# Attention logits as two single-pass products of high and low parts, with x loaded a second time

## What was changed

qa and ka become fp32r and hold high parts, and qb and kb are new, in the memory of x. Before, one fp32 matmul gave the logits of a step; now two fp32r matmuls do, each of at least 256 columns. With q = qh + ql and k = kh + kl, the first has qh twice in its 128 rows against kh and kl, the second ql and the gate rows against kh and constants. The low parts are made by VectorE out of PSUM; the second places of qh and kh are filled by two DMAs per q or k unit, which ScalarE issues after its copies. The cumulated gates are split too, so a pair of heads has eight one-row DMAs in place of four. Since qb and kb overwrite x, x is loaded again while the merge units stream.

```diff
+        qb = sb("qb", [P, 2, 2, T], F32R, low_rows)
+        kb = sb("kb", [P, 2, 2, T], F32R, low_rows)
+        low_rows.close()
         x = sb("x", [P, DC, T], F32)
...
+                for i in range(DC // 2):
+                    if n == U_MERGE + RAW + 3 + 2 * i:
+                        if i == 0:
+                            sp.wait_ge(logits_ready, 2 * TT * PAIRS)
+                        load_x(i)
...
-                        pe.wait_ge(aug_in[pair % 2], 64 * (pair // 2 + 1))
+                        pe.wait_ge(aug_in[pair % 2], 192 * (pair // 2 + 1))
...
-                    nc.tensor.matmul(psum[3 + g % 2][:, 0:(qi + 1) * P], qa[rows(e), pair % 2, e, qi * P:(qi + 1) * P],
-                                     ka[rows(e), pair % 2, e, 0:(qi + 1) * P], start=True, stop=True).then_inc(logits_ready, 1)
+                    wide = max(2, qi + 1) * P
+                    bank, queries = psum[3 + g % 2][:, 0:wide], slice(qi * P, (qi + 1) * P)
+                    nc.tensor.matmul(bank, qa[:, pair % 2, e, queries], ka[:, pair % 2, e, 0:wide], start=True, stop=False)
+                    nc.tensor.matmul(bank, qb[rows(e), pair % 2, e, queries], kb[rows(e), pair % 2, e, 0:wide],
+                                     start=False, stop=True).then_inc(logits_ready, 1)
...
-                for e, (rq, rk) in enumerate(((HD, HD + 1), (0, 1))):
+                for e, row in enumerate((HD, 0)):
                     h = 2 * pair + e
-                    act.dma_start(qa[rq:rq + 1, pair % 2, e, :], cum[h:h + 1, :]).then_inc(aug_in[pair % 2], 16)
-                    act.dma_start(ka[rk:rk + 1, pair % 2, e, :], ncum[h:h + 1, :]).then_inc(aug_in[pair % 2], 16)
+                    for k, part in enumerate((cum_h, cum_l)):
+                        q_row, k_row = row + k, row + 2 + k
+                        act.dma_start(qb[q_row:q_row + 1, pair % 2, e, :].bitcast(F32), part[h:h + 1, :].bitcast(F32)).then_inc(aug_in[pair % 2], 16)
+                        act.dma_start(kb[k_row:k_row + 1, pair % 2, e, :].bitcast(F32), part[h:h + 1, :].bitcast(F32)).then_inc(aug_in[pair % 2], 16)
...
                     last = nc.scalar.activation(dst[r, pair % 2, e, :], psum[m % 3][r, :], ACT.Copy, scale=scale)
                 last.then_inc(mix_act, 1)
+                act.wait_ge(mix_act, by_act(m) + 1)
+                for e in range(2):
+                    r = own_rows(e)
+                    other = qa[own_rows(1 - e), pair % 2, e, :] if kind == "q" else kb[r, pair % 2, e, :]
+                    act.dma_start(other.bitcast(F32), dst[r, pair % 2, e, :].bitcast(F32)).then_inc(aug_in[pair % 2], 16)
...
+                if kind in "qk":
+                    dve.wait_ge(mix_act, by_act(m) + 1)
+                    slot = (m + 3) // 5 % 2
+                    for e in range(2):
+                        r, across = own_rows(e), own_rows(1 - e)
+                        if kind == "q":
+                            last = nc.vector.scalar_tensor_tensor(out=qb[r, slot, e, :], in0=psum[m % 3][r, :], scalar=HD ** -0.5,
+                                                                  in1=qa[r, slot, e, :].bitcast(F32), op0=ALU.mult, op1=ALU.subtract)
+                        else:
+                            last = nc.vector.tensor_tensor(ka[across, slot, e, :], psum[m % 3][r, :],
+                                                           ka[r, slot, e, :].bitcast(F32), ALU.subtract)
+                    last.then_inc(mix_dve, 1)
+                    return
...
+                if dc % 2 == 0:
+                    dve.wait_ge(x_in[dc // 2], 32)
```

More of the change, by code:

```diff
@@ L198, in sem @@
             return ctx.enter_context(nc.semaphore(name))
+        low_rows = ExitStack()
+        qb = sb("qb", [P, 2, 2, T], F32R, low_rows)
+        kb = sb("kb", [P, 2, 2, T], F32R, low_rows)
+        low_rows.close()
         x = sb("x", [P, DC, T], F32)
@@ L230, in peer_block_kernel @@
         v_sb = sb("v_sb", [P, TT, CW], F32, att)
-        qa = sb("qa", [P, 2, 2, T], F32, att)
-        ka = sb("ka", [P, 2, 2, T], F32, att)
+        qa = sb("qa", [P, 2, 2, T], F32R, att)
+        ka = sb("ka", [P, 2, 2, T], F32R, att)
         probs = [sq[:, 0, :], sq[:, 1, :], rstd[:]]
@@ L246, in peer_block_kernel @@
         logf = sb("logf", [P, TT, HEADS], F32, att)
-        cum = sb("cum", [HEADS, T], F32, att)
-        ncum = sb("ncum", [HEADS, T], F32, att)
-        f_row = ncum
+        cum_h = sb("cum_h", [HEADS, T], F32R, att)
+        logits_f = ExitStack()
+        f_row = sb("f_row", [HEADS, T], F32, logits_f)
+        logits_f.close()
+        cum_l = sb("cum_l", [HEADS, T], F32R, att)
         convw = sb("convw", [P, TAPS, CC], F32, att)
@@ L457, in by_dve, with last_of, own_rows @@
         def by_dve(m):
-            return sum(k in "xB" for k in MIX[:m])
+            return sum(k in "xBqk" for k in MIX[:m])
+        def last_of(kind, m):
+            return max(k for k in range(m) if MIX[k] == kind)
+        def own_rows(e):
+            return slice(HD * e, HD * (e + 1))
         def wait_mix_out(eng, m):
-            if MIX[m] in "qkC":
+            if MIX[m] == "C":
                 eng.wait_ge(mix_act, by_act(m) + 1)
@@ L754, in rows @@
             def rows(e):
-                return slice(0, HD + 2) if e == 0 else slice(0, P)
+                return slice(0, HD + 4) if e == 0 else slice(0, P)
             def transposes(g):
@@ L1196, in mix_out @@
                     if pair >= 1:
-                        act.wait_ge(mix_dve, 2 * pair - 1)
+                        act.wait_ge(mix_dve, by_dve(last_of("x", m)) + 1)
                     nc.scalar.activation(c_in, psum[m % 3][:], ACT.Copy).then_inc(mix_act, 1)
@@ L1206, in mix_out @@
                 for e in range(2):
-                    r = slice(HD * e, HD * (e + 1))
+                    r = own_rows(e)
                     last = nc.scalar.activation(dst[r, pair % 2, e, :], psum[m % 3][r, :], ACT.Copy, scale=scale)
                 last.then_inc(mix_act, 1)
+                act.wait_ge(mix_act, by_act(m) + 1)
+                for e in range(2):
+                    r = own_rows(e)
+                    other = qa[own_rows(1 - e), pair % 2, e, :] if kind == "q" else kb[r, pair % 2, e, :]
+                    act.dma_start(other.bitcast(F32), dst[r, pair % 2, e, :].bitcast(F32)).then_inc(aug_in[pair % 2], 16)
             mix_out(0)
@@ L1607, in _ @@
             norm(0)
[L1609 to L1613, removed]
+            link(nc.vector.memset(qb[0:HD, :, 1, :].bitcast(F32), 0.0))
+            link(nc.vector.memset(kb[0:HD, :, 1, :].bitcast(F32), 0.0))
+            nc.vector.memset(qb[0:4, :, 1, :].bitcast(F32), -1.0)
+            nc.vector.memset(kb[0:2, :, 1, :].bitcast(F32), 1.0)
+            nc.vector.memset(qb[HD:HD + 4, :, 0, :].bitcast(F32), -1.0)
             nc.vector.memset(z[:, 0:TAPS - 1], 0.0)
-            link(nc.vector.memset(ka[HD:HD + 2, :, 0, :], 1.0))
+            link(nc.vector.memset(kb[HD:HD + 2, :, 0, :].bitcast(F32), 1.0))
             nc.vector.memset(nmax[:], 0.0).then_inc(rows_ready, 1)
@@ L1627, in _ @@
             nc.vector.tensor_tensor(logf[:], fz, fa[:], ALU.subtract).then_inc(logf_ready, 1)
-            dve.wait_ge(cum_ready, 1)
-            nc.vector.tensor_copy(cum[:], psum[5][0:HEADS, :]).then_inc(cum_out, 1)
-            nc.vector.tensor_scalar(ncum[:], psum[5][0:HEADS, :], -1.0, None, ALU.mult).then_inc(cum_out, 1)
             def mix_out(m):
@@ L1648, in mix_out @@
                 link(nc.vector.tensor_tensor(conv_l[:, pair, :], cv, conv_h[:, pair, :].bitcast(F32), ALU.subtract))
+            mix_out(0)
+            dve.wait_ge(cum_ready, 1)
+            nc.vector.tensor_copy(cum_h[:], psum[5][0:HEADS, :]).then_inc(cum_out, 1)
+            dve.wait_ge(cum_out, 1)
+            nc.vector.tensor_tensor(cum_l[:], psum[5][0:HEADS, :], cum_h[:].bitcast(F32), ALU.subtract).then_inc(cum_out, 1)
+            mix_out(1)
             def head_done(head):
@@ L1663, in _ @@
                         mu = 2 + k // DC
-                        if k % DC == DC - 1 and MIX[mu] in "xB":
+                        if k % DC == DC - 1 and MIX[mu] != "C":
                             mix_out(mu)
```

## The program it belongs to

```python
def forgetting_attention(q, k, v, f_logit):          # 8 heads of 64, 512 tokens, blocks of 128 queries
    log_f = jax.nn.log_sigmoid(f_logit.astype(jnp.float32))
    c = jnp.cumsum(log_f, axis=1).transpose(0, 2, 1)
...
        logits = (jnp.einsum('bhqd,bhkd->bhqk', qi, kt).astype(jnp.float32) * scale
                  + cqi[..., :, None] - c[:, :, None, :])
        logits = jnp.where(mask, logits, -jnp.inf)
        w = jax.nn.softmax(logits, axis=-1)
        return jnp.einsum('bhqk,bhkd->bhqd', w.astype(vt.dtype), vt)
...
h = rmsnorm(x, g_mix[i])
...
x = x + merged @ w_out[i]
```

## Where the time went without the edit

| | before |
|---|---|
| median of 3 runs | 1738.66 us (1738.19 to 1739.62) |
| the profiled execution | 1738.69 us, span in the trace 1737.0 us |
| chain of waits that ended last | TensorE 99% of the span |
| granted TensorE clock | full speed over the whole span |
| TensorE busy, 58 to 200 us (attention) | 141.95 of 142 us |
| VectorE busy, same stretch | 91.25 of 142 us |
| ScalarE busy, same stretch | 60.86 of 142 us |
| logits matmuls (L793) | 64 records (two to a step), 57.3 to 190.9 us |

### One profiled run, no edit

The page is one execution under the profiler, slowest core; times in us unless marked ns, Lnnn a source line. Parts: engine busy times, 40 slices in busy tenths (PEclk is TensorE's granted clock), DMA queues, the critical chain, the costliest instruction groups (busy, mean ns, idle before and its releaser), DMA issues.

```text
span 1737.0 us, 25566 instructions
## 1 busy us (share of the span) xinstructions
PE 1731.1 (100%) x9296; PEld 1493.5 (86%) x9296; DVE 1325.7 (76%) x2373; ACT 714.1 (41%) x1099; POOL 946.2 (54%) x743
## 2 busy tenths in 40 slices
PE   9999999999999999999999999999999999999998
PEld 7788888888888888899999999888888888888887
DVE  6466512458799999999999998456898888888874
ACT  7444322443332222243343343444444444444464
POOL 6332344434347777777777777336665766563200
PEclk9999999999999999999999999999999999999999
DMA  5312122338764444155444445669999999999821
GB/s 212 106 62 74 61 99 96 118 139 330 251 242 157 150 154 146 61 165 165 158 160 157 158 155 173 245 209 328 369 376 378 362 374 375 380 365 375 299 85 49
DMA packets 155741, 361.21 MB, mean 208 GB/s; under 512 B 32096, under 2 KB 73056, under 8 KB 155488
## 3 DMA queue, kind: packets, MB, share of 16 engines
q1 hardware_dynamic: 101136, 257.47, 42.4%
q0 software_dynamic: 34816, 67.41, 10.9%
q10 hardware_dynamic: 19664, 34.70, 5.4%
HBM read 298.44 MB, written 61.01 MB: 207 GB/s over the span
## 4 chain that ended last, share of the span: by engine, by line
PE 99%; ACT 0%; DVE 0%; DMA 0%; issue 0%; ACTq 0%; DVEq 0%; POOL 0%; POOLq 0%
PE pair L657 18%; PE pair L655 18%; PE pair L656 18%; PE pair L893 18%; PE pair L917 7%; PE pair L916 7%; PE pair L915 7%; PE pair L708 1%; PE pair L773 1%; PE pair L793 1%; PE pair L857 1%; PE pair L764 1%; PE pair L716 0%; PE pair L1000 0%; PE pair L903 0%; DMA ka<-ncum 0%
## 5 line engine op out<-in xcount | busy, mean ns | idle before, releaser
L609 POOL DMA_INDIRECT gates<-gate_val,gate_at x384 | 446.2, 1162 | 152.2 <-issue 113.1
L579 POOL TENSOR_TENSOR wl<-raw,wh 128x1024 fp32r<-128x1024 f32 x85 | 205.6, 2425 | 295.1 <-ACT wh L1103 284.3
L1103 ACT ACTIVATE wh<-raw 128x1024 fp32r<-128x1024 f32 x266 | 279.4, 1055 | 115.2 <-PE pair L657 98.3
L655 PE MATMUL pair<-wh,act_h 128*128 128x512 f32 x768 | 298.9, 389 | 0.0
L657 PE MATMUL pair<-wh,act_l 128*128 128x512 f32 x768 | 298.8, 389 | 0.0
L656 PE MATMUL pair<-wl,act_h 128*128 128x512 f32 x768 | 298.8, 389 | 0.0
L1714 DVE TENSOR_TENSOR wl<-raw,wh 128x1024 fp32r<-128x1024 f32 x182 | 221.2, 1219 | 42.3 <-ACT wh L1103 41.7
L628 POOL DMA_INDIRECT picked<-score_dram,score_at x128 | 150.3, 1174 | 168.9 <-PE pair L657 109.0
L655 PE MATMUL pair<-hh,wh 128*128 128x512 f32 x456 | 182.2, 400 | 0.0
L657 PE MATMUL pair<-hh,wl 128*128 128x512 f32 x456 | 178.2, 391 | 0.0
L635 POOL DMA_INDIRECT rows<-stream,row_at x128 | 140.2, 1096 | 69.3 <-PE pair L657 34.6
(11 more groups left out here) (295 smaller groups left out, 3501.6 us busy)
## 6 DMA issues: line engine op xcount, KB each, us to landing
raw<-stream SPq DMA_DIRECT2D x337, 512.0 KB, 3.7
score_dram<-gout ACTq DMA_DIRECT2D x128, 256.0 KB, 2.2
gates<-zeros SPq DMA_DIRECT2D x48, 512.0 KB, 6.5
score_in<-score_dram SPq DMA_DIRECT2D x128, 192.0 KB, 6.4
gate<-gates SPq DMA_DIRECT2D x128, 192.0 KB, 6.7
gates<-gate_val,gate_at POOLq DMA_INDIRECT x384
picked<-score_dram,score_at POOLq DMA_INDIRECT x128, 5.8
rows<-stream,row_at POOLq DMA_INDIRECT x128, 7.2
```

Of the source, the lines that this page charges most:

```text
L579: nc.gpsimd.tensor_tensor(wl[:, n % SL, :], raw[:, n % RAW, :], wh[:, n % SL, :].bitcast(F32), ALU.subtract).then_inc(lo_done, 1)
L609: nc.gpsimd.indirect_dma_start(gate_list, bass.IndirectOffsetOnAxis(ap=gate_at[:, r, k:k + 1], axis=0), gate_val[:, r, k:k + 1], None).the ...
L655: nc.tensor.matmul(out, ah, bh, start=start, stop=False)
L1103: nc.scalar.activation(wh[:, n % SL, :], raw[:, n % RAW, :], ACT.Copy).then_inc(hi_done, 1)
```

## On the chip

New time over old: 1.0117, so slower.

The changed kernel takes 1758.6 us (median of 6 runs, 1758.2 to 1760.5) where the kernel before takes 1738.6: a ratio of 1.0117, with a 95% interval of 1.0104 to 1.0130. It is 20 us slower; the forecast was 1740, and its range ended at 1746.

A forecast was written before the change was run, and what follows sets the result against it. The prediction took TensorE to bound the kernel, with 99% of the chain of waits. Against 1738.6 us before, 9 us lost against 7.3 won gave 1740 us, no clear change, with a range of 1733 to 1746.

The forecast's parts named there:

- What bounds the kernel: Whole kernel: TensorE, with 99% of the chain of waits; what its stream gains or idles in the attention moves the end.
- The gain, 0.9 us a head and 7.3 in all: Logits in the attention: two fp32r matmuls replace one fp32, saving about 0.4 us over 512 keys, 7.3 us for eight heads.
- Issues in ScalarE's stream cost time: Attention: DMA issues of 0.64 us each in ScalarE's stream make its next operation wait; all losses together 9 us.
- At the start: Before the first logits: four more gate rows cost 2.5 us, the next pair's eight rows about 1 us more; pair one perhaps 0.5.
- At q and k of pairs two and three: Four more gate rows and two copies delay ScalarE by 3.8 us at q; with k, together 5 us lost.
- The q term: At q of pairs two and three: TensorE wants the probsT copy about 2.6 us after its end, so 1.2 to 1.6 lost.
- The k term: At k of pairs two and three: as much again as at q, since k's copy must land before the pair's first logits.
- The second load of x has room in the merge: In the merge: the second load of x, 2 MB, has room; no loss was counted for it.
- VectorE's low parts beside the rest: VectorE's extra parts run beside the delays on ScalarE; no loss was counted for them.
- The way to the other side: Attention: copies land late and VectorE's low parts push back each pair's maxima, 1746 us; slower by over 0.2% had chance 0.30.

## Review

### Why the prediction was wrong

The main cause of the 20 us is the DMA issues in ScalarE's one stream of instructions. The change puts 12 of 0.6 us into it for every pair of heads where there were 4, ahead of copies and exponentials that TensorE waits for. With the same DMAs issued by SyncE the changed kernel took 1741.8 us in place of 1758.6, and the kernel before, given these issues and TensorE's wait for their landing but nothing else of the change, went from 1738.6 to 1750.9. The second cause is the place of the second load of x in SyncE's stream: moved behind one more weight unit, with the issues on SyncE, it brings 7.1 us (1741.8 to 1734.6). Without both, the change is a gain of 4 us.

Told as a sum: a gain of 6.3 us, less 17 for the issues, 7 for the load of x and 2.3 us of waits that stay when both are mended, is a loss of 20. The forecast had 7.3 won and 9 lost.

- **What bounds the kernel: right.** TensorE was busy 141.95 of 142 us in the attention before, and its waits after the change moved the end.
- **The gain, 0.9 us a head and 7.3 in all: nearly right.** The logits over 512 keys went from 0.86 to 0.46 us. With both causes removed, the eight steps from the first of pair one to the first of pair two, which have no wait, took 34.7 us in place of 36.5: 1.75 us for two heads, where 1.83 was forecast. Over all 32 steps the same kernel gained 5.3 us and waited 1.0 in between: 6.3 us of gain.
- **Issues in ScalarE's stream cost time: right in kind, but the step failed in its size, too small by half.** The forecast had 9 us for the delays of issues and rows; moving the DMAs to SyncE took 17 us off, and 2.3 us of such waits stayed even then. Its terms, by how far TensorE fell behind the kernel before over the logits steps in question (eight steps to a pair of heads; the figures are net of the gain in these steps):
  - At the start, 3.5 us were forecast for the rows, and perhaps 0.5 for pair one; 5.7 came by the first step of pair one. The first logits waited 2.1 us for the rows, near what was forecast. But ScalarE was held until 62.4 by the rows of pair one, and its copy for the convolution came 5 us later than before, so the convolution's work on VectorE ran late too. TensorE waited 2.1 us more from 72.6, for an exponential, and its clock fell to 1.2 GHz behind that.
  - At q and k of pairs two and three, 2.5 us each were forecast, and 6.0 and 4.9 came. The q term was good: 1.7 to 1.9 us waiting for the probsT copy, where 1.2 to 1.6 was forecast. The k term was "as much again" and measured 2.4 and 3.2 us. The k copies were issued late, and the second one then landed 4.4 and 4.5 us after its issue, next to a weight load issued at the same moment, where 2.3 us is the median of such a copy: 2.1 us of each wait is this landing. When SyncE issued the DMAs they landed in 2.2 to 2.4 us. The rest is half clock behind the stall of pair two, and steps that lost their slack.
  - The sum had no term for the clock. It stood at full speed in all of the kernel before; after the change it was at half for about 4 us behind each of three stalls.
- **"The second load of x has room in the merge": the step that failed outright, priced at nothing and measured at 7.1 us.** It was judged by bytes, and bytes were no trouble: with the load one unit later x comes in the same burst. What cost was order. The load has to wait for the last logits, and SyncE's next weight unit stood behind that wait; ScalarE reads this unit in its stream ahead of the last exponential and the last three probsT copies, so TensorE, waiting for a probsT copy, hung on a load issued after its own last logits. It stood still for 4.8 us, then ran at half clock for 4, 6.5 us in all in the trace. TensorE itself needs that unit only some 43 us after ScalarE reads it; the first reader decides, not the bounding engine.
- **VectorE's low parts beside the rest: right for pairs two and three.** Cut to 8 of 512 columns they left the stalls there as they were: 6.3 and 6.5 us lost over two steps each, where it was 6.2 and 6.6 with the long ones. The time was 1755.8 against 1756.0 us, with 3.4 us of added memsets in the first.
- **The way to the other side, "the copies land late and VectorE's low parts push back the maxima", 1746 us:** half of it happened, the late copies; the low parts had no share in it at pairs two and three.

On issuing engines, the Trainium skill says (DMA: Bandwidth & Descriptors, "Issuing engines are not separate DMA queues") that DMAs issued from several engines only save the sequencer time it takes to start them, "which is usually small relative to the DMA itself". The second half is no guide to the cost in this kernel: for a row of 2 KB the issue is 0.61 us and the landing 1.7, and the move was worth 17 us, since it is the work behind the issue in the same stream that pays. The first half fits most of it, but an estimated 4 of the 17 us (two landings shorter by 2.1 us each) came by copies that no longer met a weight load.

What stays open: how the 17 us divide into waiting for ScalarE's stream, slow landing and half clock was read from single traces, and not isolated by a run. Nor was it tried what the rows cost on ScalarE when the copies are not there.

### What to carry to other kernels

Count DMA issues as work of the engine that makes them (0.6 us each here, for 2 KB as for 128 KB), and ask of each what stands behind it in that engine's stream; eight in a row are 5 us in which that engine neither copies nor computes. When a wait is put into a stream of loads, look at everything behind it up to the next point with slack, and at the first reader of each load, which may be an engine that has to do something else right after. On a kernel that keeps TensorE at full clock, price a stall with the stretch at 1.2 GHz that can follow it: in the changed kernel three of four groups of stalls had one, of some 4 us. And when a copy must land before TensorE can go on, look at what other load is issued beside it: here the same copy took 2.3 or 4.5 us.

### What the runs showed of the hardware

- **The same stall, with and without half clock.** At pair three the changed kernel and the one with the x load one unit later stood idle alike (3.19 and 3.15 us for the k copy, after 1.69 and 1.74 for probsT). These are the stretches of the first from 172 us:

```profile
172.00:174.00 2.00, 0.14 (x1) 0.00 (x0) 1.39 (x3) 1.43 (x3) 1.38 (x1) 1.00 0.95 310
174.00:176.00 2.00, 0.66 (x5) 0.67 (x6) 1.63 (x4) 0.27 (x2) 0.96 (x1) 1.00 0.07 21
176.00:178.00 2.00, 2.00 (x13) 1.74 (x12) 1.41 (x5) 0.86 (x3) 0.00 (x0) 1.00 0.00 0
178.00:180.00 2.00, 2.00 (x14) 1.75 (x13) 0.67 (x2) 0.58 (x1) 0.00 (x0) 1.00 0.00 0
```

and of the second:

```profile
172.00:174.00 2.00, 0.11 (x1) 0.00 (x0) 1.37 (x3) 1.45 (x3) 1.39 (x1) 1.00 0.90 288
174.00:176.00 2.00, 0.74 (x6) 0.74 (x7) 1.65 (x4) 0.25 (x2) 0.95 (x1) 1.00 0.21 51
176.00:178.00 2.00, 2.00 (x10) 1.62 (x10) 1.41 (x5) 0.93 (x3) 0.00 (x0) 0.64 0.67 254
178.00:180.00 2.00, 2.00 (x6) 1.59 (x5) 0.08 (x1) 0.00 (x0) 0.00 (x0) 0.51 0.00 0
```

  The idle time is the same within 0.1 us, yet one stays at full clock and the other drops to half for about 4 us, which makes its next logits step 1.6 us longer. The traces differ in one thing just there: the second kernel issued a further weight load at 175.0 us (254 GB/s from 176 to 178), which in the first still stood behind the wait for the last logits. Whether that bears on the clock was not tried. But the changed kernel shows the same by itself: at pair two 1.9 and 2.4 us of idle time were followed by half clock, at pair three 1.7 and 3.2 us were not. The Trainium skill (TensorE: Matmul & The Clock Gate, "What's actually happening") says that the clock is throttled or released by how busy the engine has been recently; the fall behind idle time agrees with that, and these traces show that much the same idle time doesn't always bring it.
- **Scatter from run to run.** The changed kernel with the x load one unit later spread over 8.7 us in four runs (1751.4 to 1760.0), the one with both causes removed over 0.9 us in eight. A clock that falls behind a stall in one run and not in the next would do that, but it is not shown to be the reason: the changed kernel itself spread over only 2.3 us, and single runs of the kernel before, whose profiled run has no such stall, came up to 6 us late.
- **An issue costs about the same for 2 KB and 128 KB.** ScalarE's issue of a gate row took 0.61 us, of a copy of 64 x 512 elements 0.54 us for k and 0.58 for q (medians of eight); SyncE took 0.59 for a row and 0.33 for a weight load of 512 KB. In these the number of bytes doesn't set it.
